# Sums of squares with tokens on partitions, root and reciprocal on four columns, and a product that spreads the factor

### What is the reference?

```python
def rmsnorm(x, g):
    xf = x.astype(jnp.float32)
    y = xf * lax.rsqrt(jnp.mean(xf * xf, axis=-1, keepdims=True) + NORM_EPS)
    return y.astype(x.dtype) * g

def modulate(x, g, shift, scale):
    return rmsnorm(x, g) * (1 + scale) + shift

def conformer_conv(h, ...):
    ...
    mu = jnp.mean(uf, axis=-1, keepdims=True)
    var = jnp.mean(jnp.square(uf - mu), axis=-1, keepdims=True)
    u = ((uf - mu) * lax.rsqrt(var + NORM_EPS)).astype(u.dtype) * ln_g + ln_b
    return jax.nn.silu(u) @ pw2_w + pw2_b

def second_block(...):
    for i in range(DEPTH):          # DEPTH = 2
        ...
        x = x + 0.5 * gt1 * swiglu_2(modulate(x, g1, sh1, sc1), ffn1_wi[i], ffn1_wo[i])
        ctx = ...                   # the same for the context tokens
        hx = modulate(x, g2, sh2, sc2)
        hc = modulate(ctx, g2, ch2, cs2)
        ...                         # i = 0: conformer_conv; i = 1: windowed attention
        x = x + 0.5 * gt3 * swiglu_2(modulate(x, g3, sh3, sc3), ffn2_wi[i], ffn2_wo[i])
        ...
    return rmsnorm(x, final_g)
```

### Which lines change?

The squared tile becomes the stationary operand, 128 tokens at a time, and two columns of the 1/1024 matrix move: the sums come out with tokens on partitions, in four (or two) pairs of columns. Root and reciprocal run on 128x4 values. VectorE multiplies an identity, repeated four times, with these columns into `diag` (128x512), and TensorE multiplies the 1/1024 matrix with `diag`, which puts each token's factor on all partitions, in a PSUM bank; from there the scaling reads it. The factors 1/1024 are taken back in the root's scale and bias. In `pre_norm` this product stands between `turn_rows` and the rest of `fill`; in `conv` the 20 fillers are split into 6 ahead of it and 14 behind it.

```diff
-    put("eps", np.array([4e-5, 1e-5, 1e-6, 1.0], np.float32))
+    put("eps", np.array([4e-5, 1e-5, 1e-6, 1.0, 1e-6 / D ** 2, 0.0], np.float32))
...
-        rstd = std
+        roots = sb("roots", [P, 4])
+        diag = std
...
+            def power(self, T, bank, k):
+
+                for t in range(T // P):
+                    m = self.mm(ps[:, bank, 2 * t:2 * t + 2], square[:, k, t * P:t * P + P], c("mean")[:, 0:2], k == 0 and t == 0, k == KT - 1,
+                                skip_group_check=True)
+                if k == KT - 1:
+                    m.then_inc(stat_ready, 1)
+
+            def power_of(self, T, k):
+                self.pe.wait_ge(sq_ready, self.seen(sq_ready))
+                self.power(T, 0, k)
+
+            def spread(self, T, bank):
+
+                self.pe.wait_ge(diag_ready, self.seen(diag_ready))
+                self.mm(ps[:, bank, 0:T], c("mean"), diag[:, 0:T], True, True).then_inc(rstd_ready, 1)
+
             def follow(self, T, d):
 
                 if d >= 2:
-                    self.stat(T, 0, sq_ready, square, d - 2)
...
+                    self.power_of(T, d - 2)
...
             def pre_norm(self, T, n, l):
                 for k in range(KT) if (n, l) == (0, 0) else (6, 7):
-                    self.stat(T, 0, sq_ready, square, k)
+                    self.power_of(T, k)
                 if has_fill(n, l):
-                    self.fill(6, 7)
-                if self.turns < fills_before(l, n):
+                    self.turn_rows(7)
+                elif self.turns < fills_before(l, n):
                     self.turn_rows(3)
                 assert self.turns >= fills_before(l, n)
+                self.spread(T, 4)
+                if has_fill(n, l):
+                    self.fill_rows(6)
                 self.stream(WARM + (8 if T == 512 else 0))
...
                 self.stream(12, 2)
-                self.stats(512, 1, sq_ready, 1, square)
-                self.stream(20, 2)
+                for k in range(KT):
+                    if k % 2 == 0:
+                        pe.wait_ge(sq_ready, seen(sq_ready))
+                    self.power(512, 1, k)
+                self.stream(6, 2)
+                self.spread(512, 5)
+                self.stream(14, 2)
...
             def finish(self):
                 for k in (6, 7):
-                    self.stat(S, 0, sq_ready, square, k)
+                    self.power_of(S, k)
+                self.spread(S, 4)
...
+            def roots_of(self, T, bank):
+
+                self.f(roots[:, 0:T // P], ps[:, bank, 0:2 * (T // P):2], ACT.Sqrt, bias=c("eps")[:, 4:5], scale=1.0 / D ** 2).then_inc(std_ready, 1)
...
-                self.f(std[:, 0:T], ps[:, 0, 0:T], ACT.Sqrt, bias=c("eps")[:, 2:3]).then_inc(std_ready, 1)
+                self.roots_of(T, 0)
...
+            def diag_of(self, T):
+
+                self.dve.wait_ge(std_ready, self.seen(std_ready))
+                n = T // P
+                self.link(nc.vector.reciprocal(roots[:, 0:n], roots[:, 0:n]))
+                self.tt(diag[:, 0:T].rearrange("p (t q) -> p t q", t=n), c("ident").unsqueeze(1).broadcast_to([P, n, P]),
+                        roots[:, 0:n].unsqueeze(2).broadcast_to([P, n, P]), ALU.mult).then_inc(diag_ready, 1)
+
             def pre_norm(self, T, n, l):
...
                 if early:
                     self.take_cols(7 if has_fill(n, l) else 3)
                 assert self.taken >= fills_before(l, n)
+                self.diag_of(T)
                 self.ahead(-7 if T == 512 else -5)
                 v.wait_ge(mods_ready, 9 * l + 3 * n + 2)
-                v.wait_ge(std_ready, seen(std_ready))
+                v.wait_ge(rstd_ready, seen(rstd_ready))
                 seen(stat_ready)
-                self.link(nc.vector.reciprocal(rstd[:, 0:T], std[:, 0:T]))
+                rstd = ps[:, 4, 0:T]
...
```

More of the change, by code:

```diff
@@ L71, in columns @@
               ("cmp_add", ST * NC), ("cmp_mul", ST * NC), ("kc_cos", NC), ("kc_sin", NC),
-              ("eps", 4), ("pick", 8), ("sel32", 32), ("csil", KT * 2), ("final_g", KT), ("sink", 16), ("conv_w", KT * TAPS),
+              ("eps", 6), ("pick", 8), ("sel32", 32), ("csil", KT * 2), ("final_g", KT), ("sink", 16), ("conv_w", KT * TAPS),
               ("conv_b", KT), ("conv_ln_g", KT), ("conv_ln_b", KT), ("pw1_b", 2 * KT), ("pw2_b", KT)]
@@ L487, in build @@
         std_ready = sem("std_ready")
+        diag_ready = sem("diag_ready")
+        rstd_ready = sem("rstd_ready")
         scaled_ready = sem("scaled_ready")
@@ L904, in fill, with fill_rows @@
                 self.turn_rows(cols)
+                self.fill_rows(rows)
+            def fill_rows(self, rows):
                 if self.fills == 0:
@@ L1611, in conv @@
                 act.wait_ge(stat_ready, seen(stat_ready, 2))
-                self.f(std[:], ps[:, 1, :], ACT.Sqrt, bias=c("eps")[:, 2:3]).then_inc(std_ready, 1)
+                self.roots_of(512, 1)
                 for k in range(KT):
@@ L1664, in finish @@
                 act.wait_ge(stat_ready, seen(stat_ready))
-                self.f(std[:, 0:S], ps[:, 0, 0:S], ACT.Sqrt, bias=c("eps")[:, 2:3]).then_inc(std_ready, 1)
+                self.roots_of(S, 0)
         @block.scalar
@@ L2180, in conv @@
                 seen(stat_ready)
-                v.wait_ge(std_ready, seen(std_ready))
-                self.link(nc.vector.reciprocal(rstd[:], std[:]))
+                self.diag_of(512)
+                v.wait_ge(rstd_ready, seen(rstd_ready))
+                rstd = ps[:, 5, :]
                 for m in range(KT + 1):
                     if m < KT:
-                        self.stt(conv_out[:, m, :], conv_out[:, m, :], c("conv_ln_g")[:, m:m + 1], rstd[:], ALU.mult, ALU.mult).then_inc(scaled_ready, 1)
+                        self.stt(conv_out[:, m, :], conv_out[:, m, :], c("conv_ln_g")[:, m:m + 1], rstd, ALU.mult, ALU.mult).then_inc(scaled_ready, 1)
                     if m >= 1:
@@ L2250, in finish @@
                 v, seen = self.dve, self.seen
-                v.wait_ge(std_ready, seen(std_ready))
-                self.link(nc.vector.reciprocal(rstd[:, 0:S], std[:, 0:S]))
+                self.diag_of(S)
+                v.wait_ge(rstd_ready, seen(rstd_ready))
                 for k in range(KT):
-                    i = self.stt(wide[:, k, 0:S], x[:, k, 0:S], c("final_g")[:, k:k + 1], rstd[:, 0:S], ALU.mult, ALU.mult)
+                    i = self.stt(wide[:, k, 0:S], x[:, k, 0:S], c("final_g")[:, k:k + 1], ps[:, 4, 0:S], ALU.mult, ALU.mult)
                 i.then_inc(result_ready, 1)
```

### What does the profiler show before the change?

One profiled execution on the slowest core, in us unless ns is written; L12 is line 12 of the kernel. 1 busy time (PEld: TensorE's weight loads), 2 busy tenths in 40 slices (PEclk: granted clock), 3 DMA queues, 4 the chain that ended last, 5 costly groups with the idle time before them and its releaser, 6 DMA issues.

```text
span 3127.4 us, 51125 instructions
## 1 busy us (share of the span) xinstructions
PE 2965.4 (95%) x17586; PEld 2533.1 (81%) x17586; DVE 1637.2 (52%) x3043; ACT 1291.8 (41%) x2519; POOL 167.0 (5%) x121
## 2 busy tenths in 40 slices
PE   7999899999998999999999878999999999989998
PEld 7978789799797897788886545788878888768998
DVE  5565765555647656533335796433335333448554
ACT  4444445455544455432332444323324323335553
POOL 0000010000010100000000670000000000000000
PEclk9999899999998999999999988999999999989999
DMA  7555265555652656533333762333314233241553
GB/s 256 184 163 199 72 202 178 174 183 182 181 161 69 220 179 177 172 108 95 104 97 114 256 223 81 121 95 96 105 54 139 92 106 98 81 143 50 175 181 98
DMA packets 239052, 443.10 MB, mean 142 GB/s; under 512 B 26400, under 2 KB 27424, under 8 KB 238240
## 3 DMA queue, kind: packets, MB, share of 16 engines
q1 hardware_dynamic: 237344, 432.94, 44.1%
q0 software_dynamic: 1536, 7.86, 0.8%
HBM read 439.65 MB, written 1.05 MB: 141 GB/s over the span
## 4 chain that ended last, share of the span: by engine, by line
PE 82%; DVE 12%; issue 2%; POOL 2%; ACT 1%; DMA 1%; SPq 0%; DVEq 0%; POOLq 0%; ACTq 0%
PE ps L736 81%; DVE low L1720 1%; DVE hidden L1723 1%; POOL hidden L2306 1%; DVE zl L1723 1%; DMA raw<-weights 1%; DVE ps L1723 1%; DVE hidden L1720 1%; DVE zl L1720 1%; DVE coef L2228 1%; DVE hidden L2232 1%; POOL low L2276 1%; DVE gated L1720 1%; DVE hidden L2055 0%; DVE neg_max L2028 0%
## 5 line engine op out<-in xcount | busy, mean ns | idle before, releaser
L736 PE MATMUL ps<-zh,low 128*128 128x256 f32 (+1 forms) x4192 | 1400.6, 334 | 79.1 <-DVE low L1720 41.1
L736 PE MATMUL ps<-zl,high 128*128 128x256 f32 (+1 forms) x4192 | 1381.8, 330 | 0.0
L736 PE MATMUL ps<-zh,high 128*128 128x256 f32 (+1 forms) x4192 | 1380.9, 329 | 0.0
L1720 DVE TENSOR_TENSOR low<-raw,high 128x512 fp32r<-128x512 f32 x1276 | 843.8, 699 | 462.1 <-ACT high L1277 460.3
L1277 ACT ACTIVATE high<-raw 128x512 fp32r<-128x512 f32 x1304 | 761.7, 625 | 572.6 <-PE ps L736 499.5
L736 PEld LDWEIGHTS ps<-zh,low 128*128 128x128 f32 x4192 | 806.0, 192 | 184.0 <-DVE low L1720 42.2
L736 PEld LDWEIGHTS ps<-zl,high 128*128 128x128 f32 x4192 | 806.7, 192 | 71.8 <-issue 4.8
L736 PEld LDWEIGHTS ps<-zh,high 128*128 128x128 f32 x4192 | 806.5, 192 | 69.1
L1720 DVE TENSOR_TENSOR hidden<-gated,ps 128x256 f32 (+1 forms) x176 | 91.5, 520 | 604.2 <-ACT gated L1277 604.2
L1277 ACT ACTIVATE gated<-ps 128x256 f32<-128x256 f32 (+1 forms) x176 | 81.3, 462 | 497.3 <-PE ps L736 497.1
L736 PE MATMUL ps<-high,zl 128*128 128x512 f32 (+2 forms) x544 | 195.2, 359 | 3.8 <-DVE zl L1720 3.8
(11 more groups left out here) (190 smaller groups left out, 2016.8 us busy)
## 6 DMA issues: line engine op xcount, KB each, us to landing
raw<-weights SPq DMA_DIRECT2D x1640, 256.0 KB, 3.4
hidden<-norms POOLq DMA_DIRECT2D x4, 1024.0 KB, 7.0
cst<-consts SPq DMA_DIRECT2D x1, 1829.0 KB, 14.3
x<-x_in SPq DMA_DIRECT2D x1, 1024.0 KB, 7.0
x<-tokens_in POOLq DMA_DIRECT2D x1, 1024.0 KB, 13.8
x<-ctx_in POOLq DMA_DIRECT2D x1, 1024.0 KB, 6.4
out<-hidden POOLq DMA_DIRECT2D x1, 1024.0 KB, 5.1
ple_p<-p_in POOLq DMA_DIRECT2D x1, 512.0 KB, 7.2
```

The source lines that it names most:

```text
L736: return nc.tensor.matmul(out, lhsT, rhs, start=first, stop=last, **kw)
L1720: return nc.vector.tensor_tensor(out, a, b, op)
```

### How long did it take before?

| | |
|---|---|
| median of 3 runs | 3127.12 us |
| span of the profiled execution | 3127.4 us (its own time is not listed; the three runs took 3126.61 to 3130.42 us) |
| TensorE products busy | 2965.4 us (95%) |
| TensorE weight loads busy (they overlap products) | 2533.1 us (81%) |
| VectorE / ScalarE busy | 1637.2 us (52%) / 1291.8 us (41%) |
| chain that ended last, by engine | PE 82%, DVE 12%, issue 2%, POOL 2%, ACT 1%, DMA 1% |
| VectorE product or difference of 128x512, mean | 699 ns |
| float32 product with the 1/1024 matrix, 512 tokens | 2 passes per tile; 13 passes took 5.74 us in a row |
| granted TensorE clock in 40 slices, tenths | 9 in most, 8 in a few |

### What was expected?

The prediction took TensorE's own queue, not the norm's arithmetic, to set the end of a 512-token norm. Later starts of +9.3 us, gains of 4.2 and overheads of 0.7 made about +6 us: 3133 us, range 3127 to 3141.

### Did it help?

New time over old: 1.0084, so slower.

The kernel after took 3151.97 us (median of 4, 3139.59 to 3170.67), the kernel before 3127.22 us (median of 4) on the same chip: a ratio of 1.0084, 95% interval 1.005 to 1.0119, slower by 24.8 us. Its runs lie 31 us apart, those of before 4 us. The profiled execution took 3170.67 us, the longest of the four.

The account below looks back on a forecast made before the run.

Parts of the forecast that it names:

- The sums cost about the same, eight two-column passes in 0.95 us: Sums of squares in a 512-token norm: eight two-column passes (0.95 us) replace two wide ones of 0.43 us each.
- New idle stretches could lower the clock: Danger on the slow side: TensorE's new idle stretches could lower its clock; no size given.
- The reciprocal has slack, the fillers set the end: 512-token norm: TensorE's queue sets the end; shortening VectorE's 3.35 us reciprocal shortens a path with about 1.7 us of slack.
- The fillers start 1.5 us later, 2.7 and 2.1 us in two norms, +9.3 us: Five norms: the spread waits for VectorE ahead of the fillers, delaying them; 3 x 1.5 + 2.7 + 2.1 = +9.3 us.
- The norm ahead of attention gains 1.8 us: Norm ahead of attention, where TensorE waits six times for its tiles, 4.8 us in all: gains about 1.8 us.
- The convolution's norm gains 1.7 us, the last one 0.7: Convolution's norm, where TensorE idles 2.69 us for VectorE, gains about 1.7 us; the final norm about 0.7 us.
- Pass overheads add some 0.7 us: Overheads of the passes add some 0.7 us to the sum of the terms.
- Later waits absorb TensorE's delay: Faster side: VectorE, done about 1.8 us earlier per norm, splits weight tiles ahead; only gains stay, about 3124 us.
- the forecast's +6 us: Whole kernel: 9.3 us of delays, less 4.2 us of gains, plus 0.7 us of overheads, about +6 us.
- the five later starts: Fillers starting later in five norms: three by 1.5 us, one by 2.7, one by 2.1; +9.3 us in all.

### Why the forecast of 3133 us was too low

The main cause of the measured slowdown is TensorE's clock. The new sums of squares are float32 products that load 128 columns of weights to move two. They leave TensorE at 1.2 GHz in and behind almost every norm, also where its records show it busy without a gap (4.00 of 4.00 us at a granted clock of 0.50). With all 128 columns of the 1/1024 matrix moved in the sums, and nothing else changed, the kernel took 3136.55 us in place of 3151.97 and 3153.12 us (two sets of runs): 14 to 17 of the 25 to 28 us lost, each set taken against the runs of before beside it. Conversely, the kernel before with 24 such passes put into each of six norms, in the place of 12 fillers (products used by nothing), took 3145.04 us in place of 3125.81. The rest, 10.7 us, is by the table below mostly TensorE's longer queue: the product that spreads each token's factor over the partitions (the spread) waits for VectorE ahead of a fixed number of fillers.

From the root to the next layer's first product, in us, in the order of the norms (the last, before the store, left out):

| | 1st | 2nd (ahead of conv.) | in conv. | 3rd | 4th | 5th (ahead of attention) | 6th (256 tokens) |
|---|---|---|---|---|---|---|---|
| before | 8.6 | 8.6 | 7.2 | 8.6 | 8.6 | 8.6 | 4.9 |
| after | 13.4 | 13.7 | 8.1 | 13.0 | 12.7 | 11.9 | 8.4 |
| after, 128 columns in the sums | 10.3 | 11.2 | 5.5 | 10.3 | 10.3 | 10.3 | 8.3 |

The third row less the first is the queue (about 11 us over the seven); the second less the third is the clock, 15.0 us. The sums themselves add to that: the 64 passes of the first norm took 13.82 us with two columns and 8.10 us with 128. The row "after" is from the slowest execution, 3170.67 us; in the trace of another one, of 3156.9 us, the seven add up to 80.5 us in place of 81.2.

Point by point:

- *The sums cost about the same, eight two-column passes in 0.95 us.* This step failed. It took a pace measured on eight passes in a stretch at full clock, and put the clock that follows them at nothing. At full clock the sizes agree (24 passes took 2.84 us in the third norm). But the 64 passes of the first norm took 13.82 us, against 8.05 for the old sums, and those of the convolution's norm 10.96 against 7.03; and what the eight did not show is what longer rows leave behind: a granted clock of 0.50 for some 4 us or more, in which the turning of the modulation's rows took 1.85 us for 0.95 and the strip of modulation weights 3.64 us for 1.92 (first norm).
- *New idle stretches could lower the clock*, named as a danger without a price. The danger was the right one, the reason mostly not: with 128 columns TensorE idles up to 1.56 us ahead of the spread, and the granted clock stays at 1.00 in all 512-token norms. In the 256-token norm it may well have been right. There, with 128 columns, TensorE is busy for only 2.73 of the 4 us behind the root, and then the clock falls (0.84 in the mean of these 4 us, 0.73 in the next 4); the 18 fillers took 6.04 us, where they took 4.35 before, at a granted clock of 1.00. No run takes these idle stretches away, so the cause there stays open.
- *The reciprocal has slack, the fillers set the end.* Right: it fell from 3.35 to 0.18 us and VectorE finished the first tile of the third norm 2.6 us ahead of TensorE.
- *The fillers start 1.5 us later, 2.7 and 2.1 us in two norms, +9.3 us.* Right in kind: with 128 columns 1.7, 1.7, 1.7 and 2.6 us, and 3.4 us at 256 tokens, 11.1 us in all. The 3.4 has the lower clock in it, about 1.7 us of it (6.04 - 4.35).
- *The norm ahead of attention gains 1.8 us.* Not so: TensorE starts 1.7 us later there too, which the forecast left out, and its waits for tiles fell only from 4.8 to 3.4 us at full clock. So this norm lost about 0.3 us.
- *The convolution's norm gains 1.7 us, the last one 0.7.* At full clock the first is right (7.2 to 5.5 us), the second measured 0.6 us (from the root to the first scaled tile, 2.36 to 1.78 us). In the kernel as changed the clock ate both: 8.1 us, and 2.30 us.
- *Pass overheads add some 0.7 us*, named without a row. With 128 columns the two long rows of sums took 8.10 and 7.30 us, the old sums 8.05 and 7.03: 0.3 us together. The shorter rows were not added up.
- *Later waits absorb TensorE's delay*, the way to the other side. Partly there: fillers cut by as much as the delay gave back 3.5 us, not the 7 to 10 expected, and waits for weight tiles grew from 6.1 to 11.0 us. In the slowest execution of the changed kernel no such relief shows on balance: against before, the seven paths of the table are 26 us longer, the sums of the first and of the convolution's norm 10 us and the convolution's body 6 us, 42 us in all, and the span is 41.4 us longer.

With 128 columns, where the clock held in all but one norm, the forecast's +6 us stands against 10.7 us measured. Some 4 us of the difference are the five later starts (11.1 us for 9.3) and the norm ahead of attention (0.3 us lost for 1.8 gained); the rest was not followed. The clock's 14 to 17 us were not in the forecast.

The Trainium skill (page "TensorE: Matmul & The Clock Gate", section "Part 1: The HAM clock gate") states that a hardware monitor sets TensorE's clock by how busy it has been recently, with two levels, 1.2 and 2.4 GHz. The two levels agree with the windows, 0.50 and 1.00; being busy by the records was not enough here, 4.00 us of 4.00 at a granted clock of 0.50, and the measurement decides.

The scatter of the kernel after goes along with the clock: its four runs of 3139.59, 3149.20, 3154.74 and 3170.67 us had mean granted clocks of 0.971, 0.968, 0.967 and 0.963. That the clock is the whole of it is not shown, and not all of it is in the norms: the body of the convolution, which the change does not touch, took 212.5 us before, 218.8 in the profile of after and 208.9 in a second profile of after, from the first product of the layer to the first of its mean. The mean granted clock was 0.90 in both profiles of after, so it does not explain these 10 us. The kernel before varies as well, by 15.6 us in fifteen runs. Why was not tried.

### What carries over to other kernels?

Swapping the operands of a reduction, so that the data become the weights and a few columns move, can cost the same time by instruction durations and still slow everything behind it: read the granted clock of the stretch, not only TensorE's busy share. Where such sums are wanted, moving all 128 columns took about as long as two (24 passes in 2.95 against 2.84 us) and kept the clock in every 512-token norm. Filler products counted for one order of the queue have to be counted again when a step with a wait is put ahead of them.

### What did the runs show of the hardware?

A two-column float32 pass with its weight load takes about as long as a pass of 128 columns with its own, 0.12 us at full clock (2.84 and 2.95 us for 24). A busy TensorE fell from a granted clock of 1.00 to 0.50 within or right behind 24 two-column passes and the 8 of the row turning (third and fourth norm), and in the first norm, at half clock from the strip ahead of it, 64 two-column passes did not bring it back in 13.8 us; the row with 128 columns began at half clock as well, took 8.10 us and was at 1.00 in its last 4 us. VectorE's reciprocal took 3.35 us for 128x512, 1.75 us for 128x256 and 0.18 us for 128x4.
